# GLA output norm of a hybrid decoder step: head sums in four 32-column blocks, root and reciprocal as rows, spread from four 32-row blocks

### What is the reference?

```python
def rmsnorm(x, g):
    xf = x.astype(jnp.float32)
    xf = xf * lax.rsqrt(jnp.mean(xf * xf, axis=-1, keepdims=True) + EPS)
    return xf.astype(x.dtype) * g

def token_mixer(h, conv_buf, rg_h0, gla_S0, p):
    ...
    rg_out = rmsnorm(hs.astype(h.dtype) * jax.nn.gelu(yb), p['rg_out_norm'])
    ...
    o, S = gla_chunked(q..., k..., v..., log_a, gla_S0...)      # o: tokens x 4 heads x 128
    gla_out = rmsnorm(o.astype(h.dtype), p['gla_out_norm']).reshape(B, T, GLA_WIDTH) * jax.nn.silu(g)
    out = jnp.concatenate([rg_out, gla_out], axis=-1) @ p['w_out']
```

### Which lines change?

The sums of squares of the four heads go, with a 128x32 block of ones as the weights and the squares as the moving operand, into four blocks of 32 partitions of one bank, so that each block holds its head's sum as a row, 32 times. Root and reciprocal work on this form (128 partitions by the chunk's tokens) in `sq[:, 3]`, where they worked on 128x12 numbers. The spread takes 32 partitions of it per head as the moving operand, with a column `sel` broadcast as the weights that is one on partitions 0, 32, 64 and 96. `sel` is made once, by one VectorE instruction. The other norms keep their form.

```diff
--- before.py
+++ after.py
@@ -269,6 +269,7 @@
         vec, o = at("vec", [P, NV], o)
         rgc, o = at("rgc", [P, 8, 4], o)
         st, o = at("st", [P, 2, 2, 12], o)
+        sel, o = at("sel", [P, 8], o)
         o = (o + 63) // 64 * 64
         w_sb, ffn_end = at("w_sb", [P, 2, 6, 1024], o, F32R)
         w_raw, _ = at("w_raw", [P, 2, 6, 1024], o)
@@ -414,6 +415,7 @@
         squared, summed, sq_used = sem("squared"), sem("summed"), sem("sq_used")
 
         scaled, normed = sem("scaled"), sem("normed")
+        sel_done = sem("sel_done")
 
         bank_full = [sem(f"bank_full{b}") for b in range(8)]
         bank_free = [sem(f"bank_free{b}") for b in range(8)]
@@ -747,6 +749,11 @@
                 m = p.groups * p.T
                 if p.index >= 2:
                     act.wait_ge(scaled, p.index - 1)
+                if kind == "glo":
+                    ins = nc.scalar.activation(sq[:, 3, 0:p.N], bank("st", kind, n)[:, 0:p.N], ACT.Sqrt, bias=vec[:, V_EPS:V_EPS + 1],
+                                               scale=1.0 / P)
+                    release(ins, "st", kind, n)
+                    return
                 ins = nc.scalar.activation(st[:, p.index % 2, 0, 0:m], bank("st", kind, n)[:, 0:m], ACT.Sqrt, bias=vec[:, V_EPS:V_EPS + 1],
                                            scale=1.0 / (P * p.rows))
                 release(ins, "st", kind, n)
@@ -1029,6 +1036,9 @@
                 if p.index >= 2:
                     k2, n2 = list(NORMS)[p.index - 2]
                     full_wait(dve, "rb", k2, n2, NORMS[k2, n2].groups - 1)
+                if kind == "glo":
+                    nc.vector.reciprocal(sq[:, 3, 0:p.N], sq[:, 3, 0:p.N]).then_inc(scaled, 1)
+                    return
                 nc.vector.reciprocal(st[:, p.index % 2, 1, 0:m], st[:, p.index % 2, 0, 0:m]).then_inc(scaled, 1)
 
             def norm_sum(kind, n, q):
@@ -1353,6 +1363,8 @@
                             in1=bank("kvs", b)[:, p * P:(p + 1) * P], op0=ALU.mult, op1=ALU.add)
                     release(ins, "kvs", b)
 
+            dve.wait_ge(const_in, 32)
+            nc.vector.tensor_reduce(sel[:, 0:1], ident[:, 0:P:32], AX.X, ALU.add).then_inc(sel_done, 1)
             dve.wait_ge(down_done, DOWNS)
             nc.vector.memset(S[:, 0, :, :], 0.0)
             link(nc.vector.memset(xbuf[:, :, 0:3], 0.0))
@@ -1580,6 +1592,11 @@
                         pe.wait_ge(summed, p.sum0 + q + 1)
                     else:
                         pe.wait_ge(squared, p.sq0 + q + 1)
+                    if kind == "glo":
+                        for g in range(HEADS):
+                            ins = nc.tensor.matmul(dst[32 * g:32 * g + 32, 0:p.N], ones[:, 0:32], sq[:, g, 0:p.N], start=True, stop=True)
+                        ins.then_inc(sq_used, 1)
+                        continue
                     for g in range(p.groups):
                         for t in range(p.T):
                             c = min(t * P, p.N - P)
@@ -1591,6 +1608,15 @@
 
                 p = NORMS[kind, n]
                 pe.wait_ge(scaled, p.index + 1)
+                if kind == "glo":
+                    if n == 0:
+                        pe.wait_ge(sel_done, 1)
+                    for g in range(HEADS):
+                        rows = slice(32 * g, 32 * g + 32)
+                        fill_wait(pe, "rb", kind, n, g)
+                        filled(nc.tensor.matmul(bank("rb", kind, n, g)[:, 0:p.N], sel[rows, 0:1].to_broadcast([32, P]),
+                                                sq[rows, 3, 0:p.N], start=True, stop=True), "rb", kind, n, g)
+                    return
                 for g in range(p.groups):
                     fill_wait(pe, "rb", kind, n, g)
                     for t in range(p.T):
```

### Where does the old version spend its time?

One profiled execution on the slowest core, in us unless ns is written; L12 is line 12 of the kernel. 1 busy time (PEld: TensorE's weight loads), 2 busy tenths in 40 slices (PEclk: granted clock), 3 DMA queues, 4 the chain that ended last, 5 costly groups with the idle time before them and its releaser, 6 DMA issues. The chain is left out here.

```text
span 2498.8 us, 36680 instructions
## 1 busy us (share of the span) xinstructions
PE 2399.9 (96%) x15020; PEld 2340.9 (94%) x15020; DVE 1091.4 (44%) x1733; ACT 468.4 (19%) x662; POOL 467.7 (19%) x199
## 2 busy tenths in 40 slices
PE   5999999999999899999998999999999999999997
PEld 4999999999999889899898999889999999999997
DVE  5543344444443653464533334246344444444335
ACT  3222122122220141221310202221101111111011
POOL 2443343344431000000000000012121121222110
PEclk9999999999999999999999999999999999999997
DMA  4354453454441554565567564941101101111001
GB/s 150 142 203 170 185 191 151 170 201 179 180 153 72 182 186 153 185 213 183 204 229 269 185 253 170 340 164 34 51 34 50 49 35 50 37 47 50 34 34 72
DMA packets 88446, 352.38 MB, mean 141 GB/s; under 512 B 7840, under 2 KB 15408, under 8 KB 78128
## 3 DMA queue, kind: packets, MB, share of 16 engines
q1 hardware_dynamic: 88368, 351.24, 38.5%
HBM read 280.49 MB, written 70.72 MB: 141 GB/s over the span
## 5 line engine op out<-in xcount | busy, mean ns | idle before, releaser
L1568 PE MATMUL ps<-a_hi,w_sb 128*128 128x384 f32 (+1 forms) x2112 | 694.5, 329 | 21.0 <-DVE a_lo L1096 21.0
L1570 PE MATMUL ps<-a_hi,w_sb 128*128 128x384 f32 (+1 forms) x2112 | 692.7, 328 | 0.0
L1569 PE MATMUL ps<-a_lo,w_sb 128*128 128x384 f32 (+1 forms) x2112 | 692.4, 328 | 0.0
L666 POOL TENSOR_TENSOR w_sb<-w_raw,w_sb 128x1024 fp32r<-128x1024 f32 x132 | 319.2, 2427 | 1538.4 <-ACT w_sb L715 1538.4
L1568 PEld LDWEIGHTS ps<-a_hi,w_sb 128*128 128x128 f32 x2112 | 399.8, 189 | 22.8 <-DVE a_lo L1096 22.8
L1569 PEld LDWEIGHTS ps<-a_lo,w_sb 128*128 128x128 f32 x2112 | 400.0, 189 | 0.0
L1570 PEld LDWEIGHTS ps<-a_hi,w_sb 128*128 128x128 f32 x2112 | 399.6, 189 | 0.0
L1157 DVE SCALAR_TENSOR_TENSOR x<-ps,x 128x384 f32<-128x384 f32 (+1 forms) x528 | 279.4, 535 | 203.9 <-PE ps L1570 203.7
L1143 DVE TENSOR_TENSOR hf<-sil,ps 128x384 f32<-128x384 f32 x132 | 70.1, 531 | 666.3 <-ACT sil L767 666.2
L1568 PE MATMUL ps<-h_hi,w_sb 128*128 128x384 f32 (+1 forms) x1056 | 345.2, 327 | 0.0
L1570 PE MATMUL ps<-h_hi,w_sb 128*128 128x384 f32 (+1 forms) x1056 | 344.9, 327 | 0.0
(11 more groups left out here) (239 smaller groups left out, 2675.5 us busy)
## 6 DMA issues: line engine op xcount, KB each, us to landing
w_sb<-split SPq DMA_DIRECT2D x148, 1024.0 KB, 5.2
split<-st_w SPq DMA_DIRECT2D x60, 1024.0 KB, 4.2
st_raw<-in_mix_tiles SPq DMA_DIRECT2D x60, 512.0 KB, 5.8
w_raw<-in_ffn_gate SPq DMA_DIRECT2D x44, 512.0 KB, 3.5
w_raw<-in_ffn_up SPq DMA_DIRECT2D x44, 512.0 KB, 4.4
w_raw<-in_ffn_down SPq DMA_DIRECT2D x44, 512.0 KB, 4.3
kc<-in_cache_k SPq DMA_DIRECT2D x5, 1024.0 KB, 8.1
kc<-in_cache_v SPq DMA_DIRECT2D x4, 1024.0 KB, 9.6
```

What stands on the lines that cost most here:

```text
L666: nc.gpsimd.tensor_tensor(w_lo_sb[:, slot_, :], raw[:, slot_, :], w_hi_sb[:, slot_, :].bitcast(F32), ALU.subtract)\
L1568: nc.tensor.matmul(dst, w_h, x_h, start=start, stop=False)
L1569: nc.tensor.matmul(dst, w_h, x_l, start=False, stop=False)
L1570: return nc.tensor.matmul(dst, w_l, x_h, start=False, stop=stop)
```

### What were the times without the change?

| what | value |
| --- | --- |
| time, median of 3 runs | 2498.03 us (2496.35 to 2501.9) |
| profiled execution: its own time | 2500.64 us |
| profiled execution: span | 2498.8 us, granted TensorE clock 0.979 |
| TensorE busy | 2399.9 us (96%) |
| VectorE busy | 1091.4 us (44%) |
| ScalarE busy | 468.4 us (19%) |
| GpSimd busy | 467.7 us (19%) |
| granted clock 975 to 983 us | 1.00 |
| granted clock 983 to 993 us (after the sums of chunk 0) | 0.66 |
| granted clock 1140 to 1150 us (around the sums of chunk 1) | 1.00 |
| granted clock 1309 to 1316 us (after the sums of chunk 2) | 0.76 |
| share of the DMA engines 1303 to 1309 us | 0.97 |

### What was predicted before the run?

TensorE was taken to bound the kernel where the change acts. The terms 11.7 - 0.5 - 2 + 1.3 gave a gain of about 10 us and a forecast of 2488.5 us, range 2483 to 2496.

### What happened to the run time?

Change in run time: -0.41%.

| kernel | median us | runs | ratio to the kernel before, 95% interval |
| --- | --- | --- | --- |
| before | 2500.85 (2495.29 to 2501.91) | 7 | |
| after | 2487.38 (2480.03 to 2492.45) | 7 | 0.9959 [0.9943, 0.9975] |

The change makes the kernel 0.41% faster by the ratio, about 10 us of 2,500; the two medians differ by 13.5 us. Predicted were 2488.5 us, range 2483 to 2496. The profiled execution of the kernel after is the shortest of the seven: 2480.03 us with a span of 2478.2 us and a granted clock of 0.984, beside 2498.8 us and 0.979 before. So the two spans differ by 20.6 us where the medians differ by 13.5, and the difference has to be read stretch by stretch.

What follows compares the result with a forecast made beforehand.

Steps and rivals of the forecast that it cites:

- TensorE's saving moves the end by as much, since VectorE starts the rows only after tile 6.: TensorE, sums to normed rows: it waits 3.82 us for rows begun after tile 6, so savings move that end equally.
- Sums and spread at 0.7 to 1.0 us each, 11.7 us saved.: TensorE, per chunk: four blocks overlap, saving about 2.1 us in the sums and 1.8 in the spread, 11.7 in all.
- The prices: TensorE records in the kernel before: 0.06 us for 256 columns in 32-column blocks, 0.02 for 128 in 32-row blocks.
- The reciprocal at 5.8 ns per column, 2.4 us, hidden except 0.5 us at chunk 2.: Between sums and spread: about 2.4 us for 384 columns, hidden under the tile at chunks 0 and 1; chunk 2 may cost 0.5.
- The DMA at chunk 2 may take back 2 us.: Chunk 2: the DMA share of 0.97 may take back another 2 us of the saving.
- The clock, half of 2.7 us, counted as 1.3.: Tile 5 behind the sums: 18 matmuls ran 0.15 us slower; without one-column matmuls half, 1.3 us, counted as gain.

### Why was the prediction right, and which steps were off?

The main cause of the measured gain of 10 to 14 us (ratios 0.9959 and 0.9942 in two sets of runs) is overlap in TensorE's array. The four heads' sums, and the four heads' spreads, are each four matmuls of 384 columns that now lie in different 32-column or 32-row blocks and run beside each other. The gaps they leave in TensorE's row of weight tiles fell from 17.6 to 6.6 us over the three chunks of tokens. With the sums put into blocks that share columns and the spread taking all rows, the gaps were 16.1 us again and the kernel took 2493.7 us against 2487.4 us; as a ratio to the kernel before, 0.9982 against 0.9942.

Point by point:

- **"TensorE's saving moves the end by as much, since VectorE starts the rows only after tile 6."** Right at chunks 0 and 1, where VectorE copies out the weight tile before the output projection first: the projection waited 3.82 us for the normed rows of chunk 0 before and 3.83 us after, and 4.40 us both times at chunk 1. At chunk 2 TensorE never waits for the rows, so there the saving counts at once.
- **Sums and spread at 0.7 to 1.0 us each, 11.7 us saved.** Right in mechanism and nearly in size. They hold TensorE for 0.78 us (980.88 - 980.10) and 0.86 us (986.13 - 985.27), plus about 0.1 us on entering and 0.1 us on leaving, so 0.99 and 1.06 us in all; 11.0 us were saved. The prices came from other matmuls of the same kernel that already worked in such blocks. The Trainium skill, TensorEngine Tiling (Array Packing), section Theoretical Speedup, gives up to four times for a dimension of 32 or less. The runs agree in direction and stay under it: with entering and leaving counted, the sums took 0.99 us instead of the 3.04 us of the form whose blocks share columns (3.1 times, though that form has a cost of its own, below), the spread 1.06 us instead of the 2.58 of the form on all rows (2.4 times).
- **The reciprocal at 5.8 ns per column, 2.4 us, hidden except 0.5 us at chunk 2.** Right: 2.55 us for 384 columns, that is (2553 - 228) / 372 = 6.25 ns per column, and TensorE waited for it 0.33 us at chunk 2 and nowhere else. The slope came from sizes of 3 and 12 columns and held to 384. The Trainium skill, VectorE: DVE Perf Modes, section First, the fixed hardware budget, says that the reciprocal is an iterative divide with a repeat count of 8. No run here shows how it works inside; a copy of the same 128x384 took 0.56 us here, so this reciprocal cost between four and five copies.
- **The DMA at chunk 2 may take back 2 us.** This step failed. The high DMA share of that place (0.97) was not a wait of TensorE, neither before nor after: the three waits of over 1 us in that stretch end with VectorE and are 1.48, 2.93 and 2.04 us long both times. Something else took 1.4 us back, which the prediction did not have: 25 us behind the spread the granted clock was 0.66 over ten microseconds in both traces of the changed kernel, where it was 0.83 before. That this is near the 2 us counted for the DMA is luck.
- **The clock, half of 2.7 us, counted as 1.3.** Too small for chunk 0, where tile 5, the weight tile behind the sums, ran at 0.50 before and at 1.00 after: from the sums' end to the spread 7.0 us before and 985.27 - 980.88 = 4.4 us after. At chunk 2 the tile behind the sums went from 4.2 us at 0.67 to 3.3 us at 1.00, and at chunk 1, where the clock had not fallen, nothing was won. With dense sums that do not overlap the tile of chunk 0 took 4.3 us, so this part comes from the one-column matmuls being gone and not from the overlap. That rests on one trace of the kernel before and on five of kernels without the one-column sums (the changed kernel twice and its three variants), in all of which this tile took 4.3 to 4.4 us. So the clock gave 2.6 + 1.0 us behind the sums and took 1.4 back later in chunk 2, about 2.2 us where 1.3 were counted. Over all runs, the mean clock of the changed kernel (0.9803 and 0.9820 in two sets) is not above that of the kernel before (0.9814), so more of it may be given back elsewhere; this stays open.

The errors do not all cancel: the stretches with a norm got 13.3 and 13.6 us shorter in the two traces, where about 10 us were forecast. The time itself came out within 1.1 us of the forecast (2487.38 against 2488.5), and that is in part luck: a gain of about 10 us and a time of 2488.5 start from some 2498 us, near the 2498.03 us of three runs of the kernel before, while its seven runs have a median of 2500.85. Executions of one kernel lie 12 us apart or more (2479.7 to 2492.3 us for the changed kernel), as much as the change itself is worth, so only the gaps and the interval of the ratio carry the verdict, not one span against another.

### What carries over to other kernels?

Where small matmuls of several heads or groups stand in the row of a bound TensorE, put them into different 32-row or 32-column blocks and feed them wide; look up in the kernel's own trace what such blocks cost, by how far apart they start or as busy time over count, and not as the duration of one. Then check that the engines between the two steps (here a reciprocal of 2.55 us) fit under the tile that runs beside them. And compare stretches that the change did not touch before two spans are subtracted: here they held 7 of 20 us.

### What did the runs show of the hardware?

- Four 32-bit matmuls of 384 columns in four blocks of 32 columns, or of 32 rows, start within 0.02 us of each other and take about as long together (0.78 and 0.86 us) as one 32-column matmul that runs alone (0.77 us).
- The two records of a 32-bit matmul on 128x384 in the whole array start 0.32 us apart, so one matmul costs 0.64 us. In eight such records the step to the next tile's second matmul was 2.93 us, of which 0.35 us are the tile's own.
- Blocks of different widths in a row cost extra. Sums in blocks 128, 96, 64 and 32 columns wide took 3.04 us, four whole-array matmuls with as many moving columns 2.58 us, both counted to the next tile's second matmul. Between 128 and 96 columns the records started 0.32 us apart as always; from 96 to 64, from 64 to 32 and from 32 to the next tile 0.42 us. The Trainium skill, TensorEngine Tiling (Array Packing), section Tiling Modes, says that a change of the tiling mode drains TensorE. The 0.46 us agree with that, and so does the 0.1 us on entering and on leaving each step in the changed kernel. The runs do not separate this from other causes.
